# Dense gate and up: one product for both parts of the activations, with the halves of a bank summed by VectorE

### Which function is being tuned?

```python
D_MODEL, SEQ, D_FF_DENSE = 1024, 256, 2816

def swiglu(h, wg, wu, wd):
    return (jax.nn.silu(h @ wg) * (h @ wu)) @ wd

def reference(...):
    h = x
    for i in range(DEPTH):                       # DEPTH = 2
        hn = rmsnorm(h, norm_mix_g[i])
        h = h + hybrid_mixer(hn, ...)
        hn = rmsnorm(h, norm_ffn_g[i])
        if i % 2 == 0:
            h = h + swiglu(hn, dense_w_gate[j], dense_w_up[j], dense_w_down[j])
        else:
            h = h + moe_swiglu(hn, ...)          # top 2 of 8 experts, 3584 wide
    return rmsnorm(h, norm_final_g)
```

### What was edited?

The high and the low part of xT become two halves of one tensor, so that one 512-column product reads both against the high weights; the low weights still meet only the high part, in 256 columns. Each 128-feature tile of gate or up takes a whole bank (gate: pG and pY0, up: pU and pY1), the left half with hi x hi and lo x hi, the right half with hi x lo. VectorE sums the two halves into `sg` and `hmul` with `tensor_reduce`; silu and the multiplication then work in SBUF. The gate slot of the first step keeps its three 256-column products and only writes the third kind to the right half. The layout of xT in memory leaves each part where it was.

```diff
-        xT_hi = sb("xT_hi", [P, NT, KT, P], F32R)
-        with nc.sbuf_tensor("xT_lo", [P, NT, KT, P], F32R) as xT_lo:
+        with nc.sbuf_tensor("xT", [P, 2, NT, KT, P], F32R) as xT:
             pass
-        sb("xT_lo_first", [P, D])
+        xT_hi, xT_lo = xT[:, 0, :, :, :], xT[:, 1, :, :, :]
+        xT_both = xT[:, :, :, :, :].rearrange("p a t k s -> p (a t) k s")
+        sb("xT_first", [P, 3 * D])
...
+        GATE_TILE, UP_TILE = [pG, pY0], [pU, pY1]
...
-                act.wait_ge(slots_used, n0 + 1 + RAW * rounds)
-                act.wait_ge(hmul_ready, s + 2 * rounds)
-                act.activation(sg, pG[:, :], ACT.Silu).then_inc(silu_ready, 1)
+                act.wait_ge(gate_summed, 2 * (s + 1) + 4 * rounds)
+                act.activation(sg, sg, ACT.Silu).then_inc(silu_ready, 1)
...
+            def sum_gate(used, s):
+                dve.wait_ge(slots_used, used)
+                dve.wait_ge(hmul_ready, s)
+                for ft, bank in enumerate(GATE_TILE):
+                    dve.tensor_reduce(sg[:, ft * SEQ:(ft + 1) * SEQ],
+                                      bank[:, :].rearrange("p (a s) -> p s a", a=2), AX.X, ALU.add).then_inc(gate_summed, 1)
+
+            def sum_up(used, s):
+                dve.wait_ge(hlo_ready, s)
+                dve.wait_ge(slots_used, used)
+                for ft, bank in enumerate(UP_TILE):
+                    dve.tensor_reduce(hmul[:, ft * SEQ:(ft + 1) * SEQ],
+                                      bank[:, :].rearrange("p (a s) -> p s a", a=2), AX.X, ALU.add).then_inc(up_summed, 1)
+                dve.wait_ge(silu_ready, s + 1)
+                dve.wait_ge(up_summed, 2 * (s + 1))
+                dve.tensor_tensor(hmul, hmul, sg, ALU.mult).then_inc(hmul_ready, 1)
+
             def dense_step(n0, s, rounds, last=False):
                 it = dict(it=rounds, per=RAW)
                 split(n0 + 2, **it)
+                sum_gate(n0 + 1 + RAW * rounds, s + 2 * rounds)
                 split(n0 + 3, **it)
-                multiply(n0 + 2 + RAW * rounds, s + 2 * rounds)
+                sum_up(n0 + 2 + RAW * rounds, s + 2 * rounds)
                 split(n0 + 4, **it)
                 dense_lo(s + 2 * rounds, last)
...
-            def up_slot(n, dst, rounds):
+            def up_slot(n, tiles, rounds):
                 pe.wait_ge(lo_ready, n + 1 + RAW * rounds)
-                for ft in range(2):
-                    last = feature_tile(dst[:, ft * SEQ:(ft + 1) * SEQ], n, ft * P)
+                for ft, dst in enumerate(tiles):
+                    for k in range(KT):
+                        cols = slice(ft * P, (ft + 1) * P)
+                        end = k == KT - 1
+                        if end:
+                            pe.matmul(dst[:, 0:SEQ], eight_k(slot_lo(n))[:, k, cols], xT_hi[:, :, k, :],
+                                      start=False, stop=False)
+                        last = pe.matmul(dst[:, :], eight_k(slot_hi(n))[:, k, cols], xT_both[:, :, k, :],
+                                         start=k == 0, stop=end)
+                        if not end:
+                            pe.matmul(dst[:, 0:SEQ], eight_k(slot_lo(n))[:, k, cols], xT_hi[:, :, k, :],
+                                      start=False, stop=False)
                 last.then_inc(slots_used, 1)
...
             def dense_step(n0, s, rounds, first=False):
-                pe.wait_ge(silu_ready, s + 2 * rounds)
-                up_slot(n0, pG, rounds)
-                pe.wait_ge(hmul_ready, s + 2 * rounds)
-                up_slot(n0 + 1, pU, rounds)
+                pe.wait_ge(gate_summed, 2 * s + 4 * rounds)
+                up_slot(n0, GATE_TILE, rounds)
+                pe.wait_ge(up_summed, 2 * s + 4 * rounds)
+                up_slot(n0 + 1, UP_TILE, rounds)
                 down_slot(n0 + 2, s - 1, rounds, first=first)
```

More of the change, by code:

```diff
@@ L230, in hybrid_encoder @@
                                                            sem("pickT_ready"))
+        gate_summed, up_summed = sem("gate_summed"), sem("up_summed")
         gathered, gxhi_ready, gxlo_ready = sem("gathered"), sem("gxhi_ready"), sem("gxlo_ready")
@@ L651, in dense @@
                 split(b + 2)
-                act.wait_ge(slots_used, b + 1)
-                act.activation(sg, pG[:, :], ACT.Silu).then_inc(silu_ready, 1)
+                act.wait_ge(gate_summed, 2)
+                act.activation(sg, sg, ACT.Silu).then_inc(silu_ready, 1)
                 split(b + 3)
@@ L949, in dense @@
                 split(b + 2)
+                dve.wait_ge(slots_used, b + 1)
+                for ft, bank in enumerate(GATE_TILE):
+                    dve.tensor_reduce(sg[:, ft * SEQ:(ft + 1) * SEQ],
+                                      bank[:, :].rearrange("p (a s) -> p s a", a=2), AX.X, ALU.add).then_inc(gate_summed, 1)
                 split(b + 3)
-                multiply(b + 2, 0)
+                dve.wait_ge(slots_used, b + 2)
+                for ft, bank in enumerate(UP_TILE):
+                    dve.tensor_reduce(hmul[:, ft * SEQ:(ft + 1) * SEQ],
+                                      bank[:, :].rearrange("p (a s) -> p s a", a=2), AX.X, ALU.add).then_inc(up_summed, 1)
+                dve.wait_ge(silu_ready, 1)
+                dve.wait_ge(up_summed, 2)
+                dve.tensor_tensor(hmul, hmul, sg, ALU.mult).then_inc(hmul_ready, 1)
                 dense_lo(0)
@@ L1228, in keep_clock, with hi_first @@
                     pe.matmul(bank[:, 0:P], ident[:, :], ident[:, :], start=True, stop=True)
-            def hi_first(dst, w_hi_of, w_lo_of, m):
+            def hi_first(dst, w_hi_of, w_lo_of, m, last=None):
                 for k in range(KT):
@@ L1235, in hi_first, with lo_last @@
                     pe.matmul(dst, w_hi_of(k), xT_hi[:, :, k, :], start=k == 0, stop=False)
-                    pe.matmul(dst, w_lo_of(k), xT_hi[:, :, k, :], start=False, stop=False)
-            def lo_last(dst, w_hi_of, m):
+                    pe.matmul(dst, w_lo_of(k), xT_hi[:, :, k, :], start=False, stop=k == last)
+            def lo_last(dst, w_hi_of, m, first=None):
                 for k in range(KT):
@@ L1241, in lo_last @@
                         pe.wait_ge(xlo_ready, 4 * m + 3 + k // 4)
-                    last = pe.matmul(dst, w_hi_of(k), xT_lo[:, :, k, :], start=False, stop=k == KT - 1)
+                    last = pe.matmul(dst, w_hi_of(k), xT_lo[:, :, k, :], start=k == first, stop=k == KT - 1)
                 return last
@@ L1392, in dense @@
                 pe.wait_ge(lo_ready, b + 1)
-                for ft in range(2):
-                    hi_first(pG[:, ft * SEQ:(ft + 1) * SEQ],
+                for ft, dst in enumerate(GATE_TILE):
+                    hi_first(dst[:, 0:SEQ],
                              lambda k: eight_k(slot_hi(b))[:, k, ft * P:(ft + 1) * P],
-                             lambda k: eight_k(slot_lo(b))[:, k, ft * P:(ft + 1) * P], 1)
-                    last = lo_last(pG[:, ft * SEQ:(ft + 1) * SEQ],
-                                   lambda k: eight_k(slot_hi(b))[:, k, ft * P:(ft + 1) * P], 1)
+                             lambda k: eight_k(slot_lo(b))[:, k, ft * P:(ft + 1) * P], 1, last=KT - 1)
+                    last = lo_last(dst[:, SEQ:2 * SEQ],
+                                   lambda k: eight_k(slot_hi(b))[:, k, ft * P:(ft + 1) * P], 1, first=0)
                 last.then_inc(slots_used, 1)
-                up_slot(b + 1, pU, 0)
+                up_slot(b + 1, UP_TILE, 0)
                 for u in range(2):
```

### Where does the old version spend its time?

How to read it: one execution, slowest core, us unless ns; L and a number is a source line. 1 busy time by engine, 2 the same in 40 slices (tenths; PEclk the granted TensorE clock), 3 DMA queues, 4 the chain that set the end, 5 groups by cost and what they waited for, 6 DMA issues and landing times.

```text
span 1346.0 us, 18227 instructions
## 1 busy us (share of the span) xinstructions
PE 1329.5 (99%) x6834; PEld 1133.7 (84%) x6834; DVE 1073.6 (80%) x768; ACT 893.7 (66%) x678; POOL 25.2 (2%) x36
## 2 busy tenths in 40 slices
PE   8999999999999999999999999999999999999996
PEld 7989999988888888888888888888888888888885
DVE  5575444465779888888988888898988889898997
ACT  6354333354467778778777877877787777777774
POOL 1100000000010000000000000000000000000020
PEclk9999999999999999999999999999999999999998
DMA  9958777542989999999999999999999999999960
GB/s 334 317 183 261 247 247 248 185 148 87 349 338 409 393 370 393 383 379 369 410 359 376 393 382 377 368 410 377 360 390 385 373 371 411 375 361 384 370 254 34
DMA packets 160279, 442.71 MB, mean 329 GB/s; under 512 B 7520, under 2 KB 52832, under 8 KB 160240
## 3 DMA queue, kind: packets, MB, share of 16 engines
q1 hardware_dynamic: 158224, 435.84, 87.3%
q0 software_dynamic: 2016, 6.34, 1.3%
HBM read 424.85 MB, written 17.30 MB: 328 GB/s over the span
## 4 chain that ended last, share of the span: by engine, by line
PE 97%; DVE 1%; DMA 1%; issue 1%; ACT 0%; SPq 0%; ACTq 0%; DVEq 0%
PE pS L1207 10%; PE pS L1208 10%; PE pS L1209 10%; PE pY L1207 8%; PE pY L1209 8%; PE pY L1208 8%; PE pU L1207 6%; PE pU L1208 6%; PE pU L1209 6%; PE pG L1209 6%; PE pG L1207 6%; PE pG L1208 6%; PE pS L1479 2%; DMA raw<-in_w_in_dram 1%; DVE hn L796 1%
## 5 line engine op out<-in xcount | busy, mean ns | idle before, releaser
L776 DVE TENSOR_TENSOR w_lo<-raw,w_hi 128x2048 fp32r<-128x2048 f32 x201 | 459.4, 2290 | 137.6 <-ACT w_hi L544 136.9
L544 ACT ACTIVATE w_hi<-raw 128x2048 fp32r<-128x2048 f32 x201 | 385.3, 1917 | 186.8 <-PE pS L1209 72.2
L776 DVE TENSOR_TENSOR w_lo<-late,w_hi 128x2048 fp32r<-128x2048 f32 x144 | 330.1, 2292 | 53.2 <-ACT w_hi L544 52.2
L544 ACT ACTIVATE w_hi<-late 128x2048 fp32r<-128x2048 f32 x144 | 276.3, 1919 | 88.5 <-PE pY L1209 44.2
L1207 PE MATMUL pS<-w_hi,xT_hi 128*128 128x512 f32 x444 | 173.0, 390 | 0.0
L1209 PE MATMUL pS<-w_hi,xT_lo 128*128 128x512 f32 x444 | 172.8, 389 | 0.0
L1208 PE MATMUL pS<-w_lo,xT_hi 128*128 128x512 f32 x444 | 172.7, 389 | 0.0
L1207 PE MATMUL pY<-w_hi,hT_hi 128*128 128x512 f32 x384 | 150.3, 391 | 0.0
L1209 PE MATMUL pY<-w_hi,hT_lo 128*128 128x512 f32 x384 | 149.6, 390 | 0.0
L1208 PE MATMUL pY<-w_lo,hT_hi 128*128 128x512 f32 x384 | 149.4, 389 | 0.0
L776 DVE TENSOR_TENSOR w_lo<-late_mix,w_hi 128x2048 fp32r<-128x2048 f32 x48 | 110.0, 2292 | 12.8 <-ACT w_hi L544 11.8
(11 more groups left out here) (288 smaller groups left out, 2079.4 us busy)
## 6 DMA issues: line engine op xcount, KB each, us to landing
raw<-in_moe_w_gate_dram SPq DMA_DIRECT2D x64, 1024.0 KB, 7.2
late<-in_moe_w_up_dram SPq DMA_DIRECT2D x64, 1024.0 KB, 7.3
raw<-in_moe_w_down_dram SPq DMA_DIRECT2D x56, 1024.0 KB, 7.9
late<-in_moe_w_gate_dram SPq DMA_DIRECT2D x40, 1024.0 KB, 6.8
late<-in_moe_w_down_dram SPq DMA_DIRECT2D x40, 1024.0 KB, 7.2
raw<-in_moe_w_up_dram SPq DMA_DIRECT2D x24, 1024.0 KB, 7.4
late_mix<-in_moe_w_up_dram SPq DMA_DIRECT2D x24, 1024.0 KB, 7.5
raw<-in_w_in_dram SPq DMA_DIRECT2D x16, 1024.0 KB, 7.1
```

Source lines behind the costliest of these rows:

```text
L544: act.activation(slot_hi(n), slot_raw(n), ACT.Copy).then_inc(hi_ready, 1)
L776: dve.tensor_tensor(slot_lo(n), slot_raw(n), slot_hi(n).bitcast(F32), ALU.subtract).then_inc(lo_ready, 1)
```

### How fast was the old version?

| | |
|---|---|
| median of 3 runs | 1348.54 us (1348.48 to 1350.3) |
| profiled execution | 1347.84 us, span 1346.0 us, granted TensorE clock 0.997 |
| TensorE busy | 1329.5 us (99%), 6834 products |
| TensorE weight loads busy | 1133.7 us (84%) |
| VectorE busy | 1073.6 us (80%) |
| ScalarE busy | 893.7 us (66%) |
| chain that ended last | TensorE 97% |
| one gate or up slot, by the starts of its products | 48 products, 200.50 to 206.26 us |

### Did it help?

About level: a run takes 0.25% less time than it did.

| | before | after |
|---|---|---|
| median | 1348.54 us (1347.44 to 1350.3) | 1344.41 us (1344.16 to 1346.65) |
| profiled execution | 1347.84 us, span 1346.0 us | 1344.27 us, span 1342.4 us |
| TensorE products | 6834 | 6498 |
| TensorE weight loads busy | 1133.7 us | 1116.5 us |
| VectorE busy | 1073.6 us | 1100.0 us |

The ratio of the times is 0.9975, with a 95% interval of 0.9966 to 0.9983: the changed kernel is faster by 2.3 to 4.6 us. The medians differ by 4.1 us, the lowest runs (1347.44 and 1344.16) by 3.3 and the two profiled executions by 3.6. The products fell by 336, as counted.

A forecast was written before the change was run, and what follows sets the result against it. TensorE was taken to bound the kernel in the dense stage; 336 trios at 12 ns less each give 4.0 us, all reaching the end, for 1344.5 us, in a range of 1342.6 to 1347.0.

The forecast's parts named there:

- TensorE bounds the dense stage: Dense stage: TensorE busy 30.00 of 30.00 us, VectorE with only 14.2 to 15.1 us of work, ScalarE 11 to 13.
- The saving per trio: Dense stage, 21 of 22 slots: 348 ns instead of 360, 12 ns less on each of 336, 4.0 us.
- All of the saving reaches the end: Whole kernel: the chain that ended last is TensorE's for 97%, so all 4.0 us should reach the end.
- The tight place: Last dense step: low part done about 279.6 us, down product starts about 279.8; slower reductions cost some tenths once.
- The way to a slower kernel: Dense stage: four-run reads 30 ns slower on each of 336, costing 10.1 us, giving 1354.6; slower by over 0.2%: 0.06.

### Why the forecast of 4 us less came true, and why its sum did not

**The main cause.** One of three TensorE products of each piece of the contraction fell away in the dense stage, at the same number of streamed columns, and one 512-column product starts its successor sooner than two of 256 columns do (a trio with it takes 352.5 ns, three products of 256 columns take 360). With the 512-column product taken apart again and everything else of the change left in, the kernel took 1347.65 us against 1347.93 before (ratio 0.9998, 0.9989 to 1.0008), and the dense stage 189.08 us against 188.97 before and 186.51 with the merged product. The merged product is thus worth 2.57 us, against 0.11 us that the rest of the change cost the stage; the difference, 2.46 us, is two thirds of the 3.6 us by which the two profiled spans differ.

**TensorE bounds the dense stage: held.** With three products again, the added 26 us of VectorE work (44 reductions) lengthened the stage by 0.11 us, and the profile shows no wait of TensorE in it.

**The saving per trio: the right sign, the wrong size.** A trio is the products of one piece in one tile. The forecast took 12 ns from each of 336 trios, 228 + 120 = 348 ns instead of 360, and got 4.0 us. The trace of the changed kernel has 352.5 ns, 7.5 ns saved, 336 x 7.5 ns = 2.5 us; the dense stage became 2.46 us shorter. The term that was mis-sized is the 512-column product: its 228 ns were read where it stands among its like, and alternating with products of 256 columns it takes 235 ns, while the 256-column one behind it takes 117. Grouping the sizes (seven of 512, eight of 256, one of 512) brought the trio to 350 ns and the stage down by another 1.08 us, to 185.43. Why the alternation costs this was not found.

**What the saving is made of.** The forecast compared two distances between starts and gave no reason for them; a cost per column and a fixed part of 12 ns per product fit both (120 at 256 columns, 228 at 512). That line is wrong below 256: with 128 columns in one tile of each slot the products started 111 ns apart, not 66. So 256-column products stand close to a floor of about 111 ns, and merging pays because the 512-column product is far above it. The Trainium skill, "TensorE: Matmul & The Clock Gate", section "LDWEIGHTS (loading the stationary operand)", puts a weight load at its columns divided by 1.2, an estimate of 107 ns for 128 columns. The 111 ns are near it. The profile itself records each load as 0.19 us, and where the products start 111 ns apart the loads do too, so these records overlap and give no distance, and no run here separates the load from the issue. The same page of the Trainium skill, section "Back-to-back issue gap", gives columns divided by 2.4 plus 2.5 ns for the gap of a product by itself at the full clock, an estimate of 109 ns at 256 columns and 216 at 512. The traces have 120 and 228 at a granted clock of 1.00, each product with its own load, so here the measurement decides.

**All of the saving reaches the end: held.** The stretch from the dense stage to the last expert took 1052.11 us before and 1052.06 after.

**The part not foreseen.** 0.75 of the 3.6 us came at the very end. ScalarE waits between its last copy and the table load for the final norm, with nothing in the profile that it waits for: 4.17 us before, 1.98 after. Its program is shorter, since silu now has one wait instead of two. With one superfluous wait put back ahead of each silu but the first, the gap was 4.17 us again and the end took 11.40 us instead of 10.58; with the three products put back the gap stayed at 1.99. So the wait that fell away made the end shorter, not the products or the reductions. That it acts by the program's length or position is likely and not shown: one packet of the instruction queues falls into the short gap and four into each of the two long ones, which fits, but nothing was run to separate it. Another edit could undo the gain. So the forecast of 1344.5 us met the measured 1344.41 in part because this gain made up for the trio's mis-sized term, which is luck. So is the closeness: the forecast's gain was 4.0 us, the medians differ by 4.1, the profiled spans by 3.6 and the lowest runs by 3.3. The rest of the profiled difference, 0.34 us, lies in the start, whose end came anywhere from 93.23 to 95.50 us in the seven profiled executions; what made these 0.34 us is not known.

**The tight place: found, but it did not quite hold.** The forecast had VectorE's last low part, at 279.6 us of the old time, ready before the last down product needs it at about 279.8, and a loss of some tenths only if a reduction took over 0.69 us. The reductions took 0.68 and 0.69 us, and the loss came all the same: the last low part ended at 276.57 us and the product came 0.38 us after its neighbour instead of 0.23, 0.15 us once. With the three products put back it held: the product came 0.23 us after its neighbour. Against that kernel the merged one brings the neighbour 2.72 us earlier (276.34 against 279.06), and the last low part only 2.57 us (276.57 against 279.14). So the step that failed is that the place was reckoned at the old pace of TensorE: the saving itself uses up the slack.

**The way to a slower kernel: did not come.** It was feared that the product that reads four runs of 128 columns streams slower. With one run of 512 columns read in its place, the distances were 235 and 117 ns, as with four runs, and the stage 186.46 us (186.51).

### What carries over to other kernels?

Price a TensorE product by the distance of starts in the surroundings it will have, and look for the width below which the distance stops falling: from 128 to 256 columns it grew by 9 ns here, from 256 to 512 by 108. On these numbers, two products with the same stationary operand that are near that floor are worth merging, even if VectorE has to add the halves, as long as VectorE has room beside the next products. And when a change gains what was forecast, still split the gain by stretches: here 0.75 of 3.6 us came from a shorter idle gap of another engine at the end.

### What did the runs show that was not expected?

- Products of 128 columns start 111 ns apart, those of 256 columns 120 ns, those of 512 columns 228 ns, all at a granted clock of 1.00.
- 512 columns behind which 256 follow take 235 ns, and 230 in a group of seven; alternating costs about 3 ns a trio, 1.08 us over the stage.
- One wait more ahead of each silu but the first moves a gap of ScalarE at the end from 1.98 to 4.17 us, a thousand microseconds behind the place where they stand. One packet of the instruction queues falls into the short gap, four into the long one.
- The first 30 us vary: with a granted clock of 0.88 and 0.89 in the first two stretches of 15 us (0.50 from 12 to 18 us) the first mixer ended at 95.50 us, with 1.00 in both at 93.25. Differences under 2 us between single runs of this kernel are not read without looking there.
